# The first four weight pieces issued on ScalarE's DMA queue in an eight-core decoder trunk

**Profile.** One profiled execution on the slowest core, in us unless ns is written; L12 is line 12 of the kernel. 1 busy time (PEld: TensorE's weight loads), 2 busy tenths in 40 slices (PEclk: granted clock), 3 DMA queues, 4 the chain that ended last, 5 costly groups with the idle time before them and its releaser, 6 DMA issues.

```text
span 573.8 us, 8809 instructions; the slowest of 8 cores (571.5 to 573.8 us)
## 1 busy us (share of the span) xinstructions
PE 561.5 (98%) x3432; PEld 524.2 (91%) x3432; DVE 403.0 (70%) x585; ACT 296.9 (52%) x422; POOL 37.6 (7%) x50
## 2 busy tenths in 40 slices
PE   7999999999999999999999999999999999999995
PEld 6998999999999999999999999979998887888884
DVE  2798865677696666664455554498788758999993
ACT  5722332224455555554333333385667658878871
POOL 0000000025200000000011111160000000000001
PEclk9999999999999999999999999999999999999999
DMA  7984333344444444444444444499965448999981
GB/s 199 322 271 142 106 118 111 111 148 148 145 150 151 157 158 154 149 148 152 147 147 148 147 150 150 148 266 332 342 194 190 160 147 235 315 338 337 312 295 37
DMA packets 31577, 108.74 MB, mean 190 GB/s; under 512 B 3632, under 2 KB 5168, under 8 KB 31536
## 3 DMA queue, kind: packets, MB, share of 16 engines
q1 hardware_dynamic: 31536, 108.19, 58.0%
HBM read 107.65 MB, written 0.52 MB: 189 GB/s over the span
## 4 chain that ended last, share of the span: by engine, by line
PE 87%; DVE 6%; DMA 2%; SPq 2%; issue 1%; ACT 1%; DVEq 0%; ACTq 0%
PE bank L479 18%; PE bank L480 18%; PE bank L483 18%; PE bank L488 7%; PE bank L490 7%; PE bank L489 7%; PE bank L670 2%; DVE w_lo L1021 2%; DMA w_raw<-weights 2%; PE score_banks L479 1%; PE score_banks L480 1%; PE score_banks L483 1%; PE bank L672 1%; SPq L437 1%; PE score_banks L632 1%
## 5 line engine op out<-in xcount | busy, mean ns | idle before, releaser
L1021 DVE TENSOR_TENSOR w_lo<-w_raw,w_hi 128x1024 fp32r<-128x1024 f32 x171 | 208.6, 1241 | 32.4 <-ACT w_hi L814 29.9
L814 ACT CAST w_hi<-w_raw 128x1024 fp32r<-128x1024 f32 x171 | 173.7, 1045 | 25.1 <-PE bank L483 16.6
L479 PE MATMUL bank<-xn_hi,w_hi 128*128 128x320 f32 (+1 forms) x368 | 117.6, 320 | 1.0 <-DVE w_lo L1021 1.0
L480 PE MATMUL bank<-xn_hi,w_lo 128*128 128x320 f32 (+1 forms) x368 | 116.9, 318 | 0.0
L483 PE MATMUL bank<-xn_lo,w_hi 128*128 128x320 f32 (+1 forms) x368 | 116.9, 318 | 0.0
L479 PE MATMUL bank<-z_hi,w_hi 128*128 128x320 f32 x320 | 98.9, 309 | 0.0
L480 PE MATMUL bank<-z_hi,w_lo 128*128 128x320 f32 x320 | 98.9, 309 | 0.0
L483 PE MATMUL bank<-z_lo,w_hi 128*128 128x320 f32 x320 | 98.9, 309 | 0.0
L479 PEld LDWEIGHTS bank<-xn_hi,w_hi 128*128 128x128 f32 x368 | 69.1, 188 | 2.5 <-DVE w_lo L1021 1.4
L480 PEld LDWEIGHTS bank<-xn_hi,w_lo 128*128 128x128 f32 x368 | 69.1, 188 | 1.1 <-issue 0.2
L483 PEld LDWEIGHTS bank<-xn_lo,w_hi 128*128 128x128 f32 x368 | 69.1, 188 | 0.9
(11 more groups left out here) (219 smaller groups left out, 923.7 us busy)
## 6 DMA issues: line engine op xcount, KB each, us to landing
w_raw<-weights SPq DMA_DIRECT2D x171, 512.0 KB, 3.5
h_raw<-weights SPq DMA_DIRECT2D x15, 512.0 KB, 9.1
xq_raw<-weights SPq DMA_DIRECT2D x10, 512.0 KB, 9.8
w_raw<-weights SPq DMA_DIRECT2D x8, 256.0 KB, 9.1
h<-x_t SPq DMA_DIRECT2D x8, 224.0 KB, 8.7
gfin<-gain_final SPq DMA_DIRECT2D x1, 512.0 KB, 15.5
out_q<-final SPq DMA_DIRECT2D x2, 192.0 KB, 2.1
far_dist<-dist SPq DMA_DIRECT2D x1, 320.0 KB, 8.3
```

The source lines that it names most:

```text
L479: pe.matmul(out, w_hi[:, hi_slot(p), w], hi[:, k, cols], start=begins, stop=False)
L480: pe.matmul(out, panel_lo(p)[:, w], hi[:, k, cols], start=False, stop=False)
L814: act.copy(w_hi[:, hi_slot(p), :], panel_raw(p)).then_inc(hi_done, 1)
L1021: dve.tensor_tensor(panel_lo(p), panel_raw(p), w_hi[:, hi_slot(p), :].bitcast(F32), ALU.subtract).then_inc(lo_done, 1)
```

**Old kernel.**

| | before |
|---|---|
| time, median of 2 runs | 624.44 us (603.81 to 645.06) |
| the profiled execution's own time | 575.61 us |
| span in the profile, slowest core (all 8) | 573.8 us (571.5 to 573.8) |
| granted TensorE clock, all cores | 0.995 to 0.998 |
| busy: TensorE, VectorE, ScalarE | 98%, 70%, 52% |
| HBM read | 107.65 MB, 189 GB/s over the span |
| DMA busy, first four of 40 slices of the span | 7, 9, 8, 4 tenths |
| GB/s, first four slices | 199, 322, 271, 142 |

**Computes.**

```python
def rmsnorm(x, g):
    xf = x.astype(jnp.float32)
    y = xf * lax.rsqrt(jnp.mean(xf * xf, axis=-1, keepdims=True) + EPS)
    return (y * g.astype(jnp.float32)).astype(x.dtype)

def short_conv_mixer(h, w_in, conv_w, w_out):
    b, c, u = jnp.split(h @ w_in, 3, axis=-1)          # h @ w_in: 1024 -> 3072
    up = jnp.pad(c * u, ((0, 0), (CONV_WIDTH - 1, 0), (0, 0)))
    conv = sum(conv_w[k] * up[:, CONV_WIDTH - 1 - k: CONV_WIDTH - 1 - k + S] for k in range(CONV_WIDTH))
    return (b * conv) @ w_out

def reference(...):                                    # 512 tokens of 1024, two layers
    h = x
    # layer 0
    h = h + short_conv_mixer(rmsnorm(h, norm_mix[0]), w_a_in[0], conv_w[0], w_a_out[0])
    h = h + jnp.square(jax.nn.relu(rmsnorm(h, norm_mlp[0]) @ w_up[0])) @ w_down[0]
    # layer 1: dilated windows of attention over 3 groups of 8 heads
    kv = rmsnorm(h, norm_kv) @ w_kv
    q = rmsnorm(h, norm_mix[1]) @ w_q[0]
    ...
    h = h + o @ w_o[0]
    h = h + jnp.square(jax.nn.relu(rmsnorm(h, norm_mlp[1]) @ w_up[1])) @ w_down[1]
    return rmsnorm(h, norm_final)
```

**Modification.** ScalarE's program now begins with the issue of pieces 0 to 3 (panels 0 and 1) on its own DMA queue, ahead of its table load and of all its waits. SyncE issues the constants, all eight chunks of x, and pieces 4 to 7 in their old places among them; the whole panels follow as before. The semaphores are the same.

```diff
-EARLY, FIRST_BANKS = 4, 6
+EARLY, FIRST_BANKS, BY_ACT = 4, 6, 4
...
+        def load_half(engine, p, half, ready):
+            cols = slice(half * HALF, (half + 1) * HALF)
+            engine.dma_start(panel_raw(p)[:, cols], weights[p][:, cols]).then_inc(ready[p], 16)
...
-            def load_half(p, half, ready):
-                cols = slice(half * HALF, (half + 1) * HALF)
-                sp.dma_start(panel_raw(p)[:, cols], weights[p][:, cols]).then_inc(ready[p], 16)
-
-
             sp.dma_start(cst[:, :], consts).then_inc(cst_ready, 16)
             for k in range(KC):
                 load_x([k])
-                load_half(k // 2, k % 2, raw_ready if k % 2 else half_ready)
+                if k >= BY_ACT:
+                    load_half(sp, k // 2, k % 2, raw_ready if k % 2 else half_ready)
...
+            for k in range(BY_ACT):
+                load_half(act, k // 2, k % 2, raw_ready if k % 2 else half_ready)
             act.wait_ge(ones_ready, 1)
             act.activation(roots[:, 0:1], ones[:, 0:1], ACT.Sqrt)
```

**Predicted.** The prediction took TensorE (98% busy) to bound the whole span, transfers the first 25 us. A 1 to 2 us gain, less up to 1 us on ScalarE, mostly absorbed later, gave 623.5 us from 624.4, range 578 to 644 us.

**Outcome.** New time over old: 1.0015, so close to no change.

| | before | after |
|---|---|---|
| time, median | 575.98 us (42 runs) | 576.80 us (45 runs) |
| ratio after / before, 95% interval | | 1.0015 (1.001 to 1.002) |
| profiled execution's own time | 575.61 us | 576.78 us |
| span in the profile, cores 0 to 7 | 573.8, 571.8, 571.5, 573.6, 572.4, 572.0, 572.6, 573.4 | 571.1, 574.1, 571.3, 573.9, 574.0, 575.0, 573.7, 573.7 |

The kernel became 0.15% slower, about 0.8 us. The median of before is now 575.98 us over 42 runs, where the first two had read 603.81 and 645.06: in some executions two or more cores of a die run at a lower clock, whatever the kernel, and every ratio in this text leaves those out and so is not the quotient of the medians beside it.

A forecast was written before the change was run, and what follows sets the result against it.

The forecast's parts named there:

- The change acts in the first 25 us, where transfers set the pace: Kernel's start: TensorE waits 2.5 us for ScalarE's weight pieces, and ScalarE 5.0 us for x and 2.4 us for raw pieces.
- The saved issue time makes the first products up to 1 us earlier: SyncE's row at the start: four issues fewer save about four times 0.43 us; first products up to 1 us earlier.
- The granted clock is 1.00 and should stay so: TensorE in the early stretches: the clock granted is 1.00 and was expected to stay there.
- Up to 1 us lost on ScalarE, whose table load stands behind four issues: ScalarE's start: its table load now follows four issues, costing about 1 us at most.
- The early gain becomes a longer wait for a low part at about 40 us: TensorE at about 40 us: most of the early 1 to 2 us gain turns into waiting for VectorE's low part.
- Panel 4, the first whole one, lands when it did: Panel 4's transfer: issued at 11.99 us, it lands at about 23.4 us, after everything ahead of it, unaffected by the change.
- minus 0.5 to minus 1.5 us: Whole kernel: the net change forecast after gains, ScalarE's loss and later waiting, 0.2%.
- x or panel 4 several us later, 630 us: Strongest way to slower: the second queue splits the engines, x or panel 4 lands late, delaying VectorE's chain; 630 us.
- 578 to 644 us: Whole kernel's time: range set by scatter of the kernel before, 575.6 us profiled and 603.8 and 645.1 us timed.

**Why the prediction was wrong.**

The measured outcome was 0.15% slower, 576.80 against 575.98 us. The main cause, shown: with four pieces (256 KB each, of the weights) running beside it, the first chunk of x lands 5.7 us after its issue instead of 3.4 us (means of eight cores), TensorE stands still for up to 2.5 us, and its clock then falls to half on six of eight cores, for 3.4 us on five of them and 6.8 us on the slowest (one of eight before, for 3.4 us). There it falls on dense work whose inputs are there. With 17 instead of 12 of the products on ones that fill TensorE's start (the filler), and x nearly as late (taken at 6.7 us in the mean, after 7.0), the clock held on all cores, the first stage (all products of the first four panels) ended 1.5 us earlier in the mean, 1.3 us of it by faster products, and the kernel took 575.32 us, 0.9989 of before. The same 17 products in the kernel before changed nothing (0.9998).

- "The change acts in the first 25 us, where transfers set the pace": right for the kernel before. After it, ScalarE waited 4.5 us for TensorE in that stage on the slowest core (0.5 us before).
- "The saved issue time makes the first products up to 1 us earlier": wrong, and this is one of the two steps that failed. The first product had not waited for the issues. The first chunk of x was issued at 1.17 us in both kernels and was taken by ScalarE at 4.7 us before and 7.0 us after in the mean, and TensorE's first product of the projection moved from 6.6 to 8.2 us: the pieces that went out early took the DMA engines away from the transfer that the first product needs. While that chunk was on its way on core 5 after (1.17 to 6.73 us), ScalarE's queue (q10) moved more than SyncE's (q1), where the chunk was:

```profile
q10 hardware_dynamic: 316, 0.59, 43.0%
q1 hardware_dynamic: 342, 0.36, 37.4%
```

  (packets, MB, share of the 16 engines). With one piece on the second queue instead of four the chunk landed in 4.5 us and the kernel took 575.15 us, 0.9988 of before. This agrees with the Trainium skill, "DMA: Bandwidth & Descriptors", section "Queues, rings and completion order", where each DMA engine takes turns between the queues that have work for it.
- "The granted clock is 1.00 and should stay so": the step that decided the sign. Even the kernel before had a core whose clock fell (core 3, 0.64 from 10 to 14 us), while the step rested on the stretches of the slowest core, 0, alone. The Trainium skill, "TensorE: Matmul & The Clock Gate", section "Part 1: The HAM clock gate (the "warmup" mystery)", has the clock follow how busy the engine has lately been, with half of 2.4 GHz as its other level; the trace agrees, with 0.50 after a gap and 0.95 us instead of 0.56 for two products.
- "Up to 1 us lost on ScalarE, whose table load stands behind four issues": nothing was lost. The load ended at 3.9 us, before x was there.
- "The early gain becomes a longer wait for a low part at about 40 us": the place is wrong, as TensorE has no gap there and waits at 54 to 56 us. The mechanism is right and was seen with 17 filler products in the kernel before, where the first stage ended 0.3 us earlier and the wait grew by 0.3 us. In the kernel after it worked in the other direction: that wait shrank from 0.6 to 0 us and paid for part of the 1.6 us that the stage lost.
- "Panel 4, the first whole one, lands when it did": nearly. ScalarE took it at 21.3 us instead of 22.05 in the mean.
- The sum, "minus 0.5 to minus 1.5 us": it does not follow from its own terms. A gain of 1 to 2 us less up to 1 us, most of which does not reach the end, is less than 1 us. It measured plus 0.8 us.
- "x or panel 4 several us later, 630 us" as the way to slower: the side and the transfer were right, but x came 2.3 us later and the price was 0.8 us.
- The range, 578 to 644 us, and the 623.5 us in it: they took two executions at 603.8 and 645.1 us for the kernel's usual time, and the range left out the profiled one at 575.6 us, which 42 runs confirm (575.98). So the measured 576.80 us lies 1.2 us below it.

The timed executions agree that the clock decides. In 40 of the kernel after, 163 of 320 spans of a core had a mean clock of 0.995 or less: 128 at 0.992 to 0.995 took 573.8 us in the mean, 35 at 0.991 or less took 575.1, and the 157 others took 572.3. Of the kernel before (28 executions) 30 of 224 were at 0.995 or less, with 573.6 us, and the 194 others took 572.3 us as well. A core that keeps its clock is as fast with the change as without, but with it more cores fall. (A mean clock of 0.996 can hide a short fall, so the split is rough.) With 17 filler products and the change, none of 88 was under 0.996, and they took 572.3 us. A fall is not enough by itself: with only 7 filler products in the kernel before, 20 of 80 spans were at 0.995 or less and took 572.8 us, and the others took 572.7. In that kernel seven of eight cores ran slow products in the profile, and it still took 575.60 us, 1.0001 of before. There the products of the first stage took 1.2 us longer in the mean, but TensorE's waits between them shrank from 1.0 to 0.2 us. In the kernel after, these waits had already gone to 0.1 us through the late start, so that nothing was left to take up the slow products.

The time is that of the slowest of eight. A fall on one core in eight already sets it, which is why the two cores of the profile that ended early (571.1 and 571.3 us) show nowhere. The loss is 0.8 us and not more because before, too, the slowest core had lost time: in the profile it was one with 1.0 us of the wait at 55 us, at 573.8 us.

What stays open is why one core's clock falls and another's does not after the same gap. Gaps of 2.1 us were followed by a fall on core 6 of after, and by none on core 5 with 17 filler products, where the engine had worked for longer before. With 12 filler products a gap of 1.8 us was followed by a fall (core 5 after) and one of 1.9 us by none (core 1 before). No run here held the length of the gap fixed and varied that alone.

**What to carry to other kernels.**

Issue first what the first instruction waits for, and let little run beside it: a free queue does not bring free engines. Here the first input took 3.4 us with no early piece, 4.5 us with one and 5.7 us with four; with one the kernel became 0.12% faster, with four 0.15% slower. Read the granted clock by stretch on every core and not only on the slowest, and look at what the work is waiting for before pricing it: half clock was nearly free where inputs were short anyway (575.60 us with 7 filler products, against 575.74), and where they were there the cores that fell took 573.8 to 575.1 us instead of 572.3. When a change makes the gap in TensorE's start longer, try a longer filler: 17 products instead of 12 still left gaps of up to 2.1 us, and no clock fell.

**What the runs showed of the hardware.**

- The granted clock in the records did not always tell the pace. With 7 filler products in the kernel before, core 3 ran at half pace from 6.7 to 12.4 us, with the clock shown at 1.00:

```profile
core 3: us, PE busy (x) PEld busy (x) DVE busy (x) ACT busy (x) POOL busy (x), PEclk, DMA share, GB/s
...
7.00:12.00 5.00, 5.00 (x15) 4.57 (x16) 3.15 (x5) 3.74 (x8) 0.00 (x0) 1.00 1.01 292
12.00:15.00 3.00, 3.00 (x15) 2.81 (x15) 2.05 (x4) 3.00 (x6) 0.00 (x0) 1.00 1.04 335
```

  There are 15 products in 5 us and then 15 in 3 us. Cores 0, 2, 4 and 5 of that run began in the same way, with 1.11 us for the first two products instead of 0.67. The Trainium skill, "TensorE: Matmul & The Clock Gate", section "Seeing it yourself", warns that the clock events in a trace can be unreliable, and this agrees. Count products per microsecond beside the clock.
- The products on ones, two records each, started a record every 0.21 us up to about 5 us and every 0.11 us after it, also with the clock shown at 1.00 throughout (core 5 with the change and 17 of them). On other cores the pace changed anywhere from 3.9 to 7.1 us, and on several with 12 products it never did.
- The time from issue to landing of one and the same 224 KB transfer (the first chunk of x), issued at 1.17 to 1.18 us on every core, differed between the cores of one execution from 2.6 to 4.5 us before and from 4.3 to 6.4 us after.
